# A two-layer diffusion step: expert matrices from the third on are issued after the first gathered tokens have landed

### What does this kernel compute?

```python
def moe_ffn(h, w_router, router_bias, wg, wu, wd):
    xt = h.reshape(T, D)
    scores = jax.nn.sigmoid(xt @ w_router)
    ...
    _, eidx = lax.top_k(jnp.where(in_grp, sel, -jnp.inf), TOP_K)
    wsel = jnp.take_along_axis(scores, eidx, axis=-1)
    wsel = wsel / wsel.sum(-1, keepdims=True)
    ...
    xb = xt[row_tok].reshape(n_blocks, MOE_BLOCK, D)

    def expert_block(args):
        xblk, e = args
        a = jax.nn.silu(xblk @ wg[e]) * (xblk @ wu[e])
        return a @ wd[e]

    yb = lax.map(expert_block, (xb, block_e)).reshape(n_rows, D)
    y = jax.ops.segment_sum(yb * row_w[:, None], row_tok, num_segments=T)
    return y.reshape(B, L, D)
```

### What was edited?

Before it issues matrix number 2 (the third), SyncE waits in each layer for the semaphore of the first gather buffer, which counts up by 16 when the first block's gather has landed. `pairs(l, 0)` is the number of gathers into that buffer in earlier layers.

```diff
@@ -56,6 +56,7 @@
 LEVELS = [64, 32, 16, 8, 4, 2, 1]
 NL = len(LEVELS)
+HELD = 2
 GB = 4
@@ -507,6 +508,8 @@
                 until(sp, es_ready, l + 1)
                 for m in range(NM):
+                    if m == HELD:
+                        until(sp, xg_in[0], 16 * (pairs(l, 0) + 1))
                     if m >= NSLOT:
                         until(sp, *moe_used(l, m - NSLOT))
                     elif m == 6:
```

### What did one profiled run look like?

How to read it: one execution, slowest core, us unless ns; L and a number is a source line. 1 busy time by engine, 2 the same in 40 slices (tenths; PEclk the granted TensorE clock), 3 DMA queues, 4 the chain that set the end, 5 groups by cost and what they waited for, 6 DMA issues and landing times. The chain is left out here.

```text
span 1868.6 us, 23486 instructions
## 1 busy us (share of the span) xinstructions
PE 1690.7 (90%) x8944; PEld 836.9 (45%) x8944; DVE 749.7 (40%) x1159; ACT 367.1 (20%) x660; POOL 307.9 (16%) x398
## 2 busy tenths in 40 slices
PE   7999999878998999999699999997879989998994
PEld 3464554635545333333246445544554533343431
DVE  0145676457476111111170665573755631010105
ACT  1233122134101000000150421222430100100003
POOL 0011265300000000001240211670000000000014
PEclk9999999989997999999889999998999899999996
DMA  9721021375303999999733012007411179999974
GB/s 331 261 109 46 6 93 51 117 278 193 125 34 128 394 398 357 390 366 348 269 135 143 11 51 89 22 35 271 165 39 68 63 282 397 401 349 350 387 270 185
DMA packets 149734, 374.09 MB, mean 200 GB/s; under 512 B 9800, under 2 KB 26840, under 8 KB 143992
## 3 DMA queue, kind: packets, MB, share of 16 engines
q1 hardware_dynamic: 123524, 296.88, 42.9%
q10 hardware_dynamic: 17684, 46.87, 6.9%
q0 software_dynamic: 8416, 28.84, 4.2%
HBM read 339.74 MB, written 32.83 MB: 199 GB/s over the span
## 5 line engine op out<-in xcount | busy, mean ns | idle before, releaser
L979 PE MATMUL psum<-sb_arena 128*32 128x512 f32 (+2 forms) x2160 | 428.6, 606 | 12.3 <-DMA sb_arena<-w_up 6.1
L706 PE MATMUL psum<-sb_wA,sb_arena 128*128 128x512 f32 x720 | 330.3, 606 | 0.8 <-ACT sb_arena L1105 0.8
L979 PE MATMUL psum<-sb_wA,sb_arena 128*32 128x512 f32 (+2 forms) x1152 | 290.3, 597 | 6.9 <-DVE sb_arena L2048 2.6
L979 PEld LDWEIGHTS psum<-sb_arena 128*32 128x32 f32 (+2 forms) x2160 | 132.7, 122 | 214.2 <-issue 207.9
L706 PEld LDWEIGHTS psum<-sb_wA,sb_arena 128*128 128x128 f32 x720 | 132.3, 192 | 147.0 <-issue 140.8
L1503 DVE TENSOR_TENSOR sb_arena<-sb_arena 128x320 f32<-128x320 f32 (+8 forms) x254 | 175.6, 732 | 13.3 <-POOL sb_arena L1424 4.0
L1673 DVE COPY_PREDICATED sb_arena<-sb_masks,psum 128x640 f32<-128x640 uint8 x128 | 112.4, 878 | 86.9 <-PE psum L768 67.3
L979 PEld LDWEIGHTS psum<-sb_wA,sb_arena 128*32 128x32 f32 (+2 forms) x1152 | 89.4, 125 | 127.4 <-issue 122.3
L697 PE MATMUL psum<-sb_arena,sb_wA 128*128 128x128 f32 (+1 forms) x512 | 140.4, 435 | 0.0
L937 PE MATMUL psum<-sb_wA,sb_arena 128*128 128x512 f32 x320 | 139.3, 593 | 0.0
L2048 DVE COPY sb_arena<-psum 128x1024 f32<-128x1024 f32 x25 | 30.6, 1225 | 262.9 <-PE psum L969 262.9
(11 more groups left out here) (214 smaller groups left out, 1700.7 us busy)
## 6 DMA issues: line engine op xcount, KB each, us to landing
sb_arena<-w_up SPq DMA_DIRECT2D x23, 2048.0 KB, 20.3
sb_arena<-w_down SPq DMA_DIRECT2D x21, 2048.0 KB, 19.3
sb_wA<-w_gate SPq DMA_DIRECT2D x16, 2048.0 KB, 15.2
sb_arena<-w_gate SPq DMA_DIRECT2D x16, 2048.0 KB, 21.1
sb_wA<-w_in SPq DMA_DIRECT2D x12, 2048.0 KB, 10.6
sb_wA<-w_down SPq DMA_DIRECT2D x11, 2048.0 KB, 15.8
sb_wA<-w_ada SPq DMA_DIRECT2D x10, 2048.0 KB, 8.1
sb_arena<-w_ada SPq DMA_DIRECT2D x10, 2048.0 KB, 7.6
```

The source lines that it names most:

```text
L706: mm = pe.matmul(unit_bank(n), hT[:, k, t * P:(t + 1) * P], w[:, k, :], start=k == 0, stop=k == KD - 1)
L979: mm = pe.matmul(out[r, :], act_T[:, k, r], w[:, k, cs], start=k == 0, stop=k == kn - 1)
```

### What were the times without the change?

| | |
|---|---|
| median of 3 runs | 1868.76 us |
| the profiled execution | 1870.42 us, span 1868.6 us |
| TensorE busy | 1690.7 us (90%) |
| VectorE busy | 749.7 us (40%) |
| DMA | 374.09 MB, mean 200 GB/s over the span |
| expert stage of layer 0 | first matrix issued at 595.2 us, last at about 880 us |
| expert stage of layer 1 | first matrix issued at 1505.58 us, last at about 1790 us |
| TensorE's waits for expert matrices | w_up 7.8 us in 3 waits, w_down 5.3 us in 2 and 2.5 us in 1 |

### What happened to the run time?

Run time stayed within half a per cent, up by 0.42%.

The kernel takes 1876.8 us (median of 5 runs, 1875.86 to 1879.25) against 1869.91 us for the kernel before on the same chip: ratio 1.0042, 95% interval 1.0027 to 1.0057, so 7.9 us slower, 5 to 11 (the two medians alone differ by 6.9 us; wherever a difference to the kernel before is given with an interval, it is worked out from the ratio). The profiled execution took 1879.25 us, its span is 1877.4 us.

The account below looks back on a forecast made before the run. The prediction took the stream of expert matrices to limit each expert stage's first stretch. Layer 1's 4.4 us and layer 0's 3 us summed to 7.4 us, shaded down slightly: 1875.0 us, range 1869.5 to 1881.0.

Parts of the forecast that it names:

- The stream is the limit there, so lost stream reaches the end: First stretch of each expert stage: the matrix stream limits, DMA engines at about 395 GB/s, so lost time reaches the end.
- The hole costs 4.4 us of stream: After two matrices the engines idle 7 us; the first two gathers fill 2.6 us, leaving 4.4 us of stream lost.
- Layer 0 has 1.5 us of slack and pays 3 us: Layer 0's experts: same pattern of issues, TensorE a little later, so 1.5 us of slack and 3 us of cost.
- Layer 1 has no slack and pays all of 4.4 us: Layer 1's experts: TensorE's waits at 1535.6 and 1601.0 us leave no slack, so all 4.4 us are paid.
- An earlier gather gains nothing: Layer 1's start: an earlier gather gains nothing, because TensorE runs warm-up products until about 1523.4 us anyway.
- The other side: matrices three and four land no later and a wait goes: Gathers leave contended queues, matrices land no later, the 1.7 us wait at 1535.6 vanishes: about 1867 us; no separate chance given.

### Why was the prediction nearly right in its sum and wrong in its split?

**The cause.** The change costs 7.9 us because it leaves a hole in the stream of expert matrices, and TensorE pays for it mostly in layer 0. It holds back the third expert matrix until the first gathered tokens have landed. Two matrices, 4.2 MB, last the DMA engines only until about 14 us after the first issue; the third comes at 16.3 to 17.7 us. The stream has a hole, and the fourth matrix, which TensorE needs 29.6 us after the first issue, lands at 33.0 us in layer 0 and not at 29.5. TensorE waits 3.6 us, and its clock is halved for 6.8 us, 5.3 of them at work, which costs 2.5 us more. With the wait in layer 0 alone the kernel was 4.5 us slower, with the wait in layer 1 alone 1.5 us, not distinct from nothing. With the same wait put two matrices later, where four matrices cover the gather, the kernel took 1868.5 us against 1870.3 us before (ratio 0.9998), so the hole is the cause and not the waiting of SyncE. With a longer hole (third matrix held until the first block is transposed) it took 1890 us; its one trace accounts for 1885 us of them, and the rest stays open.

**"The stream is the limit there, so lost stream reaches the end": right in direction.** The time went from 1869.9 to 1876.8 us; 1875.0 was forecast.

**"The hole costs 4.4 us of stream": at the upper end.** The fourth matrix landed 2.5 to 4.4 us later than before, counted from the first issue. What made my sum too large is its start: it had the engines at 395 GB/s from 1.3 us after the first issue, but the kernel before moved only 81 and 213 GB/s in the two slices of 1.5 us up to 1509 us, 0.44 MB where my sum had 0.83, so the two matrices last about 1 us longer than I had it. My length of the gather was wrong as well, without moving the sum: I counted 6 us from its issue to its landing and it took 4.5 to 5.3 us with the third matrix held back (7.3 and 7.4 us before, beside the matrices), but it was issued up to 2 us later, and the third matrix came at 16.3 to 17.7 us, where I had 16.9. The Trainium skill ("DMA: Bandwidth & Descriptors", Queues, rings and completion order) says that each DMA engine takes turns between the queue rows that have work, packet by packet; the gather's 7.3 us beside up to four matrices and 4.7 us beside the rest of two agree with it.

**"Layer 0 has 1.5 us of slack and pays 3 us": wrong, it has none and pays more.** The matrix landed at 29.5 us and was needed at 29.6. With the wait in layer 0 alone the kernel was 4.5 us slower (interval 2.2 to 6.9), and in its profile 4.2 us were lost at the fourth matrix: 3.0 waited and the rest from half clock. I had left the clock out of the sum. In the six blocks after it TensorE never waits for a matrix, so nothing shortens the delay there; at the next wait, 139 us later, 0.2 us came back.

**"Layer 1 has no slack and pays all of 4.4 us": wrong.** With the wait in layer 1 alone the kernel was 1.5 us slower, interval -0.6 to 3.4. It does lose 2.6 us at the fourth matrix. But 65 us later TensorE waits for the stream again, and there the kernel before waited 3.7 us and then ran 80 products in 16.97 us, partly at half clock; with the wait in layer 1 alone it waited 2.7 us and ran them in 14.14 us. So 1.0 us of TensorE's lateness is absorbed by that wait, and another 2.8 us come back because the clock did not fall behind it. I had seen that wait in the chain, and had read it as proof that layer 1 pays in full. For the landing of that matrix this holds (it came 2.7 us later, counted from the first issue), but what TensorE gets done behind a wait depends on the clock too.

How firm is that? The 1.0 us is plain: the wait is shorter because TensorE comes later. That the shorter wait also kept the clock up is not shown. In seven of the eight profiles (the kernel before, the change twice, five variants) there is such a wait; after 3.71, 3.68 and 3.78 us the 80 products took 16.97, 16.63 and 16.80 us, after 3.49, 2.71, 2.58 and 0.39 us 14.14 us each. The eighth, with the longest hole, had no wait there. But the execution with 3.49 us had no hold in layer 1, so the half clock also goes away without the change; how often, no trace here tells. Layer 1's experts also took 2.0 and 2.6 us less than in the profile of the kernel before in the two other profiles without a hold in layer 1, and 1.4 less, 1.4 less and 1.7 us more in three with it. That spread is as large as the cost, so the small cost of layer 1 rests on the timed runs, and how it comes about is in part argued. Nor is the length of the wait all: in layer 0 a wait of 2.1 to 2.5 us for a w_down matrix was followed by 8.78 us for 32 products in seven of the eight profiles and by 7.09 us in one. The Trainium skill ("TensorE: Matmul & The Clock Gate", HAM oscillation) describes a kernel whose products start slow after each wait for data. The profiles here agree for some waits, as with products of 1.07 us in place of 0.63 after 3.59 us in layer 0, and not for others, as with the full clock after 3.49 us in layer 1.

**The two errors cancelled, and that was luck.** Layer 0 paid 4.5 us in place of 3 and layer 1 paid 1.5 in place of 4.4: 6.0 us together, 7.9 us (5 to 11) for the change as a whole, and 7.4 us in my sum.

**"An earlier gather gains nothing": right.** In layer 0 it landed at 15.8 us instead of 18.1 us after the first issue, and TensorE began with its first gate products 21.4 us after the first issue in both. In layer 1 of one execution with the change TensorE did use it and began its transposes at 16.0 us and not 17.8, but then it only waited the longer for the fourth matrix, 7.9 us.

**"The other side: matrices three and four land no later and a wait goes": did not happen.** The wait for the fourth matrix grew in layer 1, from 1.7 us (0.2 us in two other profiles without a hold there) to 2.7, 3.1 and 7.9 us.

What stays open: how much of the cost is the half clock. Three unread products in TensorE's wait kept the clock up in the trace and were expected to bring 2.5 to 3.8 us. The kernel took 1876.3 us against 1877.3 us without them; the ratios, 1.0029 and 1.0049, put them 3.7 us apart, but their intervals overlap, so neither nothing nor the full gain is excluded.

### What carries over to other kernels?

A wait in front of a stream of transfers is free as long as what is already in flight lasts longer than the wait: here four matrices of 2 MB (about 30 us) hid it as far as can be measured, two (14 us) did not. Compare the landing of the first transfers with the moment of the awaited event. To price a late transfer, look at each place where the consumer waits for the stream: at the first it pays the wait and any slow clock behind it, and at a later one part of that can come back, as in the traces of layer 1.

### What did the runs show that I had not expected?

- The first gather of a layer, 128 rows, took 7.1 to 7.4 us from issue to landing beside up to four matrices and 4.5 to 5.3 us beside the remainder of two or fewer.
- In layer 0 the clock was at its half level for 3.4, 6.8 and 10.2 us around waits of 3.0, 3.6 and 8.7 us, but it fell before the wait was over, and the longest wait did not slow the products most: the 64 behind it took 8.4, 9.7 and 9.0 us, where they take 7.1 at full clock. Where the wait had been filled down to 1.0 us they took 7.1 us.
- With one wait filled with unread products 3.5 us were lost at the fourth matrix in layer 0, and without them 6.1 and 4.2 us in the two profiles of the change; in layer 1 a longer wait came back further on.
